# A scan stage and a mixing stage joined into one pipelined loop over chunks, with spills to DRAM

## The diff under test

The forward scan and the mixing stage become one loop of steps. Step cc does chunk cc of the scan, the transposes of y of chunk cc-2, the projection of chunk cc-3, the residual of chunk cc-4, and the second norm and the transposes of chunk cc-5. The four last steps stand between feed-forward matmuls, after inner steps 1, 3, 5 and 7. The barriers are gone. z, B and C are stored to DRAM during the backward scan and read back per chunk; the mixed x is stored per chunk and read back at the end. The PSUM banks are dealt anew: scores, transposes of y and transposes ahead of the feed-forward part share one bank, the projection has one bank, and the scores are copied to SBUF by ScalarE. The two reciprocal roots per tile move from ScalarE (Ln, Exp) to GpSimd (pow). The modulation of h2 becomes separate VectorE instructions (two in each of eight steps of the loop, the rest in the feed-forward part). The SBUF layout changes with it.

```diff
+    z_d = nc.dram_tensor("z_spill", [128, 16 * 768], BF16, kind="Internal").ap()
+    bc_d = nc.dram_tensor("bc_spill", [128, 16 * 1024], BF16, kind="Internal").ap()
+    x1_d = nc.dram_tensor("x_mixed", [T, D], F32, kind="Internal").ap()
...
+        def pool_step(pool, cc):
+            if 6 <= cc <= LAST + 4:
+                pool_rstd_out(pool, cc - 4)
+            if 4 <= cc <= LAST + 2:
+                pool_rstdy(pool, cc - 2)
+            if cc < LAST:
+                pool_hmul(pool, cc)
+                if cc + 1 < LAST:
+                    pool_xw(pool, cc + 1, 0, (cc + 1) % 2)
+            if cc <= LAST:
+                pool.wait_ge(*off_v.at(cc, 1, 1))
+                pool.tensor_tensor(out=t1[cc % 2], in0=t1[cc % 2], in1=t2, op=ALU.add).then_inc(*off_s.inc(cc))
+            if 3 <= cc <= LAST + 1:
+                pool.wait_ge(*yva.at(cc - 1))
+                pool.wait_ge(*z_ld[(cc - 1) % 3].at(cc - 1))
+                y = yvs[(cc - 1) % 2]
+                pool.tensor_tensor(out=y, in0=y, in1=zr[(cc - 1) % 3], op=ALU.mult).then_inc(*yz.inc(cc - 1))
+            if 6 <= cc <= LAST + 4:
+                pool_rstd_ffn(pool, cc - 4)
+
         def pool_scan(pool):
...
+        def sp_spill(sp):
+
+            sp.dma_start(out=z_d, in_=z_tok.rearrange("p a b -> p (a b)")).then_inc(*z_st.landed())
+            sp.dma_start(out=bc_d, in_=BC.rearrange("p a b c -> p (a b c)")).then_inc(*bc_st.landed())
+            sp.wait_ge(*bc_st.at())
+            sp.wait_ge(*z_st.at())
...
+        def sp_scan(sp):
+            sp_bc(sp, 2)
+            sp_bc(sp, 3)
+            sp_z(sp, 2)
+            sp_z(sp, 3)
+            sp_x_again(sp, 2)
+            for cc in range(2, LAST + 6):
+                if cc + 2 <= LAST:
+                    sp_bc(sp, cc + 2)
+                    sp_z(sp, cc + 2)
+                if 2 <= cc - 4 <= LAST:
+                    sp_x_mixed(sp, cc - 4)
+                if 3 <= cc - 2 <= LAST:
+                    sp_x_again(sp, cc - 2)
+
...
         def pe_scores(pe, cc):
-            t0 = (cc - 2) * 128
-            if cc >= 4:
-                pe.wait_ge(*wmu.at(cc - 2, 3))
+
+            pe.wait_ge(*bc_ld[cc % 3].at(cc))
+            if cc >= 5:
+                pe.wait_ge(*ynT.at(cc - 3))
+            elif cc >= 3:
+                pe.wait_ge(*scp.at(cc - 1))
             for g in range(4):
-                ins = pe.matmul(PB(SC[cc % 2])[:, g * 128:(g + 1) * 128], lhsT=xbcBC[:, g, t0:t0 + 128], rhs=xbcBC[:, 4 + g, t0:t0 + 128],
+                ins = pe.matmul(PB(TB)[:, g * 128:(g + 1) * 128], lhsT=bcr[cc % 3][:, g, :], rhs=bcr[cc % 3][:, 4 + g, :],
                                 start=True, stop=True)
             ins.then_inc(*sco.inc(cc))
...
         def pe_ytr(pe, cc):
             pe.wait_ge(*nrm.at("yn", cc))
-            if cc + 2 < NCH:
-                pe.wait_ge(*hst.at(cc + 2, 0, 0))
+            if cc >= 5:
+                pe.wait_ge(*h2_a.at(cc - 3))
+                pe.wait_ge(*h2_v.at(cc - 3))
+            elif cc + 2 <= LAST:
+                pe.wait_ge(*scp.at(cc + 2))
             for j in range(6):
-                ins = pe.transpose(out=PBH(ST0)[:, j * 128:(j + 1) * 128], in_=yn[:, j * 128:(j + 1) * 128], identity=ident)
+                ins = pe.transpose(out=PBH(TB)[:, j * 128:(j + 1) * 128], in_=yn[:, j * 128:(j + 1) * 128], identity=ident)
             ins.then_inc(*ytr.inc(cc))
+
+        def pe_out(pe, c, nh):
+            i = c - 2
+            if (c, nh) == (2, 0):
+                pe.wait_ge(*wo_s.at(5))
+                pe.wait_ge(*wor_ld.at())
+            pe.wait_ge(*ynT.at(c))
+            if nh or c > 2:
+                pe.wait_ge(*omul.at(*((c, 0) if nh else (c - 1, 1))))
+            for k in range(8):
+                lt = YfT[:, k, i * 128:(i + 1) * 128] if k < 2 else hinB[:, i, (k - 2) * 128:(k - 1) * 128]
+                w = woutr if k < 2 and i >= 8 else wout
+                ins = pe.matmul(PB(OB), lhsT=lt, rhs=w[:, k, nh * 512:(nh + 1) * 512], start=(k == 0), stop=(k == 7))
+            ins.then_inc(*omm.inc(c, nh))
+
+        def pe_xtr2(pe, c):
+            pe.wait_ge(*ns.at(c))
+            if c + 5 <= LAST:
+                pe.wait_ge(*scp.at(c + 5))
+            elif c + 2 <= LAST:
+                pe.wait_ge(*ynT.at(c + 2))
+            else:
+                pe.wait_ge(*h2_a.at(c - 1))
+                pe.wait_ge(*h2_v.at(c - 1))
+            for j in range(8):
+                ins = pe.transpose(out=PBH(TB)[:, j * 128:(j + 1) * 128], in_=xs2[c % 2][:, j * 128:(j + 1) * 128], identity=ident)
+            ins.then_inc(*ntr.inc(c))
+
+        def pe_step(pe, cc):
+            if cc <= LAST:
+                pe_expo(pe, cc, 0)
+                pe_off(pe, cc, 0)
+            if 3 <= cc <= LAST + 1:
+                pe_y(pe, cc - 1, 2)
+            if cc <= LAST:
+                pe_expo(pe, cc, 1)
+            if 7 <= cc <= LAST + 5:
+                pe_xtr2(pe, cc - 5)
+            if cc <= LAST:
+                pe_off(pe, cc, 1)
+            if 3 <= cc <= LAST + 1:
+                pe_y(pe, cc - 1, 3)
+            if cc <= LAST:
+                pe_expo(pe, cc, 2)
+            if 5 <= cc <= LAST + 3:
+                pe_out(pe, cc - 3, 0)
+            if 4 <= cc <= LAST + 2:
+                pe_ytr(pe, cc - 2)
+            if cc <= LAST:
+                if cc < LAST:
+                    pe.wait_ge(*off_v.at(cc, 1, 1))
+                    pe_state(pe, cc, 0, cc % 2, ST)
+                pe_y(pe, cc, 0)
+                pe_expo(pe, cc, 3)
+            if 5 <= cc <= LAST + 3:
+                pe_out(pe, cc - 3, 1)
+            if cc <= LAST:
+                if cc < LAST:
+                    pe_scores(pe, cc + 1)
+                pe_y(pe, cc, 1)
 
...
         def pe_scan(pe):
             pe_bwd(pe)
             pe.wait_ge(*lr_ld.at("l", 3, 1))
             pe_scores(pe, 2)
...
+                    if hh == 0 and fc in tail_at:
+                        pe_step(pe, tail_at[fc])
...
+        def act_scores(act, cc):
+            act.wait_ge(*sco.at(cc))
+            if cc >= 4:
+                act.wait_ge(*wmu.at(cc - 2, 3))
+            act.activation(out=S_s[cc % 2], in_=PB(TB), func=AF.Identity).then_inc(*scp.inc(cc))
...
+        def act_step(act, cc):
+            if cc <= LAST:
+                act.wait_ge(*hst.at(cc - 1, 0, 1))
+                if cc > 2:
+                    act.wait_ge(*off_ps.at(cc - 1, 0))
+                act.activation(out=hF_bf, in_=hF[(cc - 1) % 2], func=AF.Identity).then_inc(*hin.inc(cc, 0))
+                act_expo(act, cc, 0)
+            if 4 <= cc <= LAST + 2:
+                act_yn(act, cc - 2)
+            if cc <= LAST:
+                act_expo(act, cc, 1)
+            if 7 <= cc <= LAST + 5:
+                act_h2(act, cc - 5)
+            if cc <= LAST:
+                act_expo(act, cc, 2)
+            if 6 <= cc <= LAST + 4:
+                act_nsq(act, cc - 4)
+            if 5 <= cc <= LAST + 3:
+                act_osq(act, cc - 3, 0)
+            if 4 <= cc <= LAST + 2:
+                act_ynT(act, cc - 2)
+            if cc <= LAST:
+                act_expo(act, cc, 3)
+            if 5 <= cc <= LAST + 3:
+                act_osq(act, cc - 3, 1)
+            if 3 <= cc <= LAST + 1:
+                act_ysq(act, cc - 1)
+            if cc < LAST:
+                act_scores(act, cc + 1)
...
+        def dve_omul(dve, c, nh):
+            half = slice(nh * 512, (nh + 1) * 512)
+            if c > 2:
+                dve.wait_ge(*res.at(c - 1))
+            dve.wait_ge(*osq.at(c, nh))
+            dve.tensor_tensor(out=tt[:, half], in0=PB(OB), in1=G1[:, half], op=ALU.mult).then_inc(*omul.inc(c, nh))
+
+        def dve_resid(dve, c):
+            dve.wait_ge(*ors.at(c))
+            dve.wait_ge(*omul.at(c, 1))
+            dve.wait_ge(*x_in[c % 3].at(c))
+            dve.scalar_tensor_tensor(out=xr[c % 3], in0=tt, scalar=ssa[:, c - 2, 3:4], in1=xr[c % 3], op0=ALU.mult,
+                                     op1=ALU.add).then_inc(*res.inc(c))
+
+        def dve_xs2(dve, c):
+            dve.wait_ge(*nrs.at(c))
+            if c >= 4:
+                dve.wait_ge(*ntr.at(c - 2))
+            dve.tensor_scalar(out=xs2[c % 2], in0=xr[c % 3], scalar1=ssb[:, c - 2, 1:2], scalar2=None, op0=ALU.mult).then_inc(*ns.inc(c))
+
...
+        def dve_step(dve, cc):
+            if 7 <= cc <= LAST + 5:
+                dve_xs2(dve, cc - 5)
+            if cc <= LAST:
+                dve_w(dve, cc, 0)
+            if 6 <= cc <= LAST + 4:
+                dve_resid(dve, cc - 4)
+            if cc <= LAST:
+                dve_off(dve, cc, 0)
+                dve_w(dve, cc, 1)
+            if 7 <= cc <= LAST + 5:
+                dve_h2(dve, cc - 5)
+            if cc <= LAST:
+                dve_off(dve, cc, 1)
+            if 3 <= cc <= LAST + 1:
+                dve_y(dve, cc - 1)
+            if cc <= LAST:
+                dve_w(dve, cc, 2)
+            if 5 <= cc <= LAST + 3:
```

(172 more changed lines are left out.)

223 lines of the change are left out of this document (88 added, 135 removed).

## The program it belongs to

```python
# per chunk of 128 tokens, 4 groups, 12 heads of 64, state 128; both directions
scores = einsum('bcqgn,bcsgn->bcqsg', Cq, Bq)
y_diag = einsum('bcqsg,bcqsgr,bcsgrp->bcqgrp', scores, decay, xq)
y_off  = einsum('bcqgn,bcgrpn,bcqgr->bcqgrp', Cq, h_in, exp(a_cs))
y = rms_norm((y_diag + y_off + xs * d_skip) * silu(z), g_ssd)
m = concat([fourier_mix(u_f), y]) @ w_out
x = x + gm * rms_norm(m, g_post_mix)
h = modulate(rms_norm(x, g_pre_ffn), shift, scale)
x = x + gf * rms_norm((silu(h @ w_gate) * (h @ w_up)) @ w_down, g_post_ffn)
```

## The kernel as it stood

| | us |
|---|---|
| median of 3 timed runs | 1238.15 (1237.1 to 1242.73) |
| the profiled execution, slowest core's span | 1235.8 (all cores 1225.8 to 1235.8) |
| TensorE matmul busy | 1065.8 (86%) |
| VectorE busy | 502.9 (41%) |
| ScalarE busy | 415.6 (34%) |
| GpSimd busy | 281.1 (23%) |
| bytes moved by the core's DMA queues | 91.70 MB |

### Its profile

How to read it: one execution, slowest core, us unless ns; L and a number is a source line. 1 busy time by engine, 2 the same in 40 slices (tenths; PEclk the granted TensorE clock), 3 DMA queues, 4 the chain that set the end, 5 groups by cost and what they waited for, 6 DMA issues and landing times.

```text
span 1235.8 us, 18113 instructions; the slowest of 8 cores (1225.8 to 1235.8 us)
## 1 busy us (share of the span) xinstructions
PE 1065.8 (86%) x5853; PEld 532.5 (43%) x5853; DVE 502.9 (41%) x858; ACT 415.6 (34%) x811; POOL 281.1 (23%) x346
## 2 busy tenths in 40 slices
PE   1389999979995569999987766999999999999997
PEld 1244555534454335454543333444444444444443
DVE  3342325565544866565655653222211044222034
ACT  3252224423443535555554574111111021111021
POOL 5020000001101655555541000111202231122101
PEclk9999999989996555555558897999999999999999
DMA  9949265166610000000306323556645489679412
GB/s 211 159 111 138 19 147 56 13 93 86 88 48 18 9 1 2 1 1 2 69 1 137 94 77 52 68 69 79 78 64 76 55 138 177 85 103 133 56 35 119
DMA packets 101584, 91.70 MB, mean 74 GB/s; under 512 B 20632, under 2 KB 90904, under 8 KB 101368
## 3 DMA queue, kind: packets, MB, share of 16 engines
q0 software_dynamic: 90240, 55.63, 35.2%
q1 hardware_dynamic: 11256, 34.93, 8.9%
HBM read 137.39 MB, written 8.78 MB: 118 GB/s over the span
## 4 chain that ended last, share of the span: by engine, by line
PE 71%; DMA 9%; DVE 6%; ACT 6%; issue 5%; POOL 2%; DVEq 0%; ACTq 0%; POOLq 0%; SPq 0%
PE ps L1065 12%; PE ps L1072 12%; PE ps L1097 9%; PE ps L762 7%; DMA arena<-w_in 5%; DMA arena<-w_ada 4%; PE ps L788 4%; PE ps L748 3%; PE ps L937 3%; PE ps L1113 3%; PE ps L936 3%; PE ps L1031 3%; PE ps L962 2%; DVE arena L1580 1%; DVE arena L1587 1%
## 5 line engine op out<-in xcount | busy, mean ns | idle before, releaser
L1065 PE MATMUL ps<-arena 128*128 128x512 bf16 x704 | 168.0, 382 | 4.3 <-SPq L656 3.3
L1072 PE MATMUL ps<-arena 128*128 128x512 bf16 x704 | 166.6, 379 | 0.0
L762 PE MATMUL ps<-arena 128*128 128x512 bf16 (+3 forms) x664 | 143.0, 365 | 15.0 <-DMA arena<-w_in 12.0
L1721 DVE TENSOR_TENSOR arena<-arena,ps 128x512 bf16<-128x512 bf16 x88 | 60.5, 688 | 233.3 <-PE ps L1072 233.3
L1366 ACT ACTIVATE arena<-ps 128x512 bf16<-128x512 f32 x88 | 52.5, 597 | 243.8 <-PE ps L1065 243.8
L1097 PE MATMUL ps<-arena 128*128 128x512 bf16 x528 | 117.8, 383 | 4.1 <-DVE arena L1732 3.1
L1065 PEld LDWEIGHTS ps<-arena 128*128 128x128 bf16 x704 | 69.0, 98 | 88.6 <-issue 6.7
L1072 PEld LDWEIGHTS ps<-arena 128*128 128x128 bf16 x704 | 69.0, 98 | 83.6 <-issue 0.8
L762 PEld LDWEIGHTS ps<-arena 128*128 128x128 bf16 (+1 forms) x664 | 64.5, 99 | 82.6 <-issue 20.8
L1268 ACT ACTIVATE arena<-ps 128x384 bf16<-128x384 f32 x128 | 61.2, 492 | 88.9 <-PE ps L937 88.7
L1602 DVE TENSOR_TENSOR arena<-arena,ps 128x768 bf16<-128x768 bf16 x64 | 61.1, 954 | 73.8 <-ACT arena L1268 73.4
(11 more groups left out here) (184 smaller groups left out, 1478.3 us busy)
## 6 DMA issues: line engine op xcount, KB each, us to landing
arena<-x SPq DMA_DIRECT2D x32, 512.0 KB, 4.8
arena<-w_ada POOLq DMA_DIRECT2D x12, 1024.0 KB, 12.4
arena<-w_gate POOLq DMA_DIRECT2D x22, 512.0 KB, 6.9
arena<-w_up POOLq DMA_DIRECT2D x22, 512.0 KB, 8.9
arena<-w_down POOLq DMA_DIRECT2D x44, 256.0 KB, 5.1
out<-arena SPq DMA_DIRECT2D x16, 512.0 KB, 2.8
arena<-w_in POOLq DMA_DIRECT2D x16, 256.0 KB, 9.7
arena<-dftc SPq DMA_DIRECT2D x8, 256.0 KB, 5.5
```

Source lines behind the costliest of these rows:

```text
L762: ins = pe.matmul(PB(pa)[0:wc, 0:ntok], lhsT=w[:, k, 0:wc], rhs=rhs, start=(k == 0), stop=(k == 7))
L1065: ins = pe.matmul(PB(gb), lhsT=wgs[n % 2][:, k, fi * 128:(fi + 1) * 128], rhs=h2T[:, k, tok0:tok0 + 512], start=(k == 0), stop=(k == 7))
L1072: ins = pe.matmul(PB(ub), lhsT=wus[n % 2][:, k, fi * 128:(fi + 1) * 128], rhs=h2T[:, k, tok0:tok0 + 512], start=(k == 0), stop=(k == 7))
L1721: dve.tensor_tensor(out=hT[:, fc, tg * 512:(tg + 1) * 512], in0=sg[tg], in1=PB(1 if tg == 0 else 3), op=ALU.mult).then_inc(*hid.inc(hh, fc ...
```

## Expected

The prediction took TensorE's clock to decide the merged loop, expecting it full most of the time at 15 us per chunk: 1238 - 68 (loop 245 instead of 313) + 15 (feed-forward part) = 1185 us, range 1150 to 1250.

## On the chip

Change in run time: +2.8%.

| | before | after |
|---|---|---|
| median of timed runs | 1238.06 us | 1274.14 us |
| profiled execution, slowest core's span | 1235.8 us | 1268.7 us |
| first feed-forward matmul, in the span | 761.69 us | 747.48 us |
| feed-forward part to the end | 474.1 us | 521.2 us |
| moved by the core's DMA queues | 91.70 MB | 123.19 MB |

The change makes the kernel slower: ratio 1.0275, 95% interval 1.025 to 1.03. The two profiles close: the feed-forward part begins 14.2 us earlier and lasts 47.1 us longer, 32.9 us together, which is the difference of the spans.

The account below looks back on a forecast made before the run.

Parts of the forecast that it names:

- The scan and the mixing stage: Forward scan plus mixing: about 313 us before; as one loop 16 x 15 + 5 = 245 us, 68 less.
- the clock decides: Merged loop: VectorE and ScalarE near 11.6 us per chunk, TensorE about 10 at full clock, so TensorE's clock decides.
- full most of the time: Merged loop: projection bursts recur every chunk with little idle time, so TensorE's full clock was expected mostly.
- the 15 us: Merged loop: time per chunk, with full clock mostly, in-order waits and one bank each for projection and transposes.
- about 11.6 us per chunk: Merged loop: VectorE 7.5 plus 4.1 us per chunk, ScalarE 6.7 + 4.2 + 0.6 us, both near 11.6.
- The last projections and their drain: Feed-forward part: the last two projections and their drain, between feed-forward matmuls, cost TensorE 15 us.
- The spills: Spilled 7.3 MB: mostly hidden under the backward scan; filling and spills together add 5 us to the loop.
- The named way to the other side: Loop clock stays at half: chunk 19.5 us, loop 317, nothing saved, kernel 1257 us; slower by over 0.5%: 0.17.

## Looking back

### Why the prediction was wrong

The forecast was 1185 us, 53 us faster; the kernel went from 1238 to 1274 us, 36 us slower. The main cause is the order of work in each engine's own list. Each engine waits in order, and the merged loop put work that was not urgent ahead of work that TensorE waits for. Two swaps show it, each made alone on the changed kernel: with VectorE emptying the off-diagonal product before the decay product and the residual the kernel took 1240.74 us, 0.9988 of the kernel before and 36 us less than the changed kernel, by the ratios, each taken against the kernel before on the same chip; with GpSimd's part of each last step ahead of its weight loads it took 1260.19 us, 14 us less. The mixed x read back beside the output stores cost about 14 us more: without 12 of the 16 reads the kernel took 1263.36 us.

- The scan and the mixing stage were put at 313 us, joined at 245 us. The first number is the trace's. The second failed: the loop ran from the first exponent at 445.7 us to 747.48, 302 us, because a chunk took 20.42 us and not 15. Of the 5.4 us, 3.4 were the wait of TensorE on VectorE's order: with VectorE's off-diagonal product first the chunk was 17.04 us. About 1.5 more were the half clock in one place, and about 0.6 remain.
- The forecast said that the clock decides, and that it would be full most of the time. The second part failed: the clock was granted 0.64 in the loop, and in every chunk the first half of the projection ran at the half clock (3.52 us) and the second at the full one (1.85 us). The first part was too strong: the order of work cost more. With VectorE's new order and four extra matmuls per chunk the granted clock was 0.91, and still the kernel took 0.9996 of the kernel before, against 0.9988 with the new order alone. The first projection half, which stands on the chain, was still at 3.3 us there. In the few chunks of that run in which this half ran at the full clock (1.90 us), the chunk took 15.6 us and its neighbours 17.4 and 17.6. So the half clock in this place costs 1.5 to 2 us per chunk, and the 15 us would have been nearly right with both the order and the clock as assumed. Extra matmuls on the changed kernel, with its old order, gained 15 us. The Trainium skill, page "TensorE: Matmul & The Clock Gate", section "What's actually happening", says that the throttled level is the default and that activity lifts it; the alternation of 3.52 and 1.85 us in every chunk agrees.
- VectorE and ScalarE were put at about 11.6 us per chunk. For VectorE this was mis-sized: in the run with the new order and the extra matmuls it was busy 13.7 us per chunk, and ScalarE 10.5. Operations that lengthen beside GpSimd account for about that much: one decay product of the four went from 0.95 to 2.11 us and the residual from 1.28 (in a stage where GpSimd idled) to 2.49, 2.4 us per chunk together. The decay product read its scores from PSUM before and took 953 to 956 ns each of 64 times, also beside GpSimd's products; from SBUF it takes up to 2257. The Trainium skill, page "GPSIMD Engine Reference", section "1. Specifications", says that GpSimd shares its SBUF interfaces with VectorE and that VectorE instructions with two SBUF inputs contend with it. The trace agrees: the two that lengthen have two SBUF inputs, while VectorE's off-diagonal product, which reads one of its two inputs from PSUM, took 1.00 to 1.02 us for its two parts, alone and beside GpSimd's product of 1.47 us in the kernel with the new order. The rows look like turns in which the one that starts first keeps its time: a decay product that began 0.13 us ahead of a GpSimd product took 0.99 us, and GpSimd's took 2.35 instead of 1.64. Moving the scores to SBUF was the part of the change that made the decay product one of these; this is read from the rows, and no run put the scores back.
- In-order waits were in the 15 us as an allowance, with no wait named. Busy times per engine were summed and the largest taken. What set the chunk was a chain across three lists: ScalarE's cast of the state, TensorE's off-diagonal product, the two tasks ahead in VectorE's list, its eviction.
- The last projections and their drain were to cost TensorE 15 us in the feed-forward part. Mis-sized: the four gaps took 30.7 us, and moved in one piece ahead of the feed-forward part the four steps took 28.6 us, the kernel 1273.55 us. The 15 us are near TensorE's own work there: in the first gap of 13.95 us its operations are 0.61, 1.89, 0.49 and 3.57 us long, and the rest is waiting.
- The spills were to be mostly hidden under the backward scan. Right for z, B and C: the forward scan began at 445.7 us, no later than the 449.13 of before. Wrong by omission for the mixed x, which the forecast's 7.3 MB left out: by the shapes it adds 16.8 of the 31.5 MB that the queues moved more. Its reads fall where outputs are stored and weights are fetched, and TensorE then waited 9 to 14 us; without 12 of the 16 reads these waits were gone.
- The named way to the other side, the half clock throughout and 1257 us, was near the time for the wrong reason. It gave the feed-forward part 15 us where it lost 47, and the loop a chunk of 19.5 us from TensorE's work alone, while the measured 20.42 come in large part from waits, at a clock between the levels.

The three edits that gained 36, 14 and 14 us were not run together; their sum would bring 1274 us to about 1210, and that is a sum and not a measurement. The feed-forward part's 47.1 us are 30.7 for the gaps, 11.5 for the weights, and about 5 that were not traced to a cause; the gate matmuls right behind the first two gaps, 2.73 and 2.99 us in place of 1.73, are 2.3 of them.

### What to carry to other kernels

When stages are merged into one loop, write down for every wait of the bottleneck engine what stands ahead of the awaited operation in the other engine's list, and put evictions that free a bank first; a sum of busy times per engine misses all of it. Work put between the matmuls of a later stage is hidden only if the other engines' shares of it can start before TensorE arrives, so look for an instruction in their lists that waits for TensorE itself. Before raising a clock, look at the clock of the pieces that stand on the chain, and not at the average: here 0.91 instead of 0.70 gained nothing that could be measured, because the one long piece on the chain stayed at the half clock, and where it did not, the chunk was 1.8 us shorter.

### What the runs showed of the hardware

- The same VectorE product, both inputs in SBUF, took 0.95 us alone and 2.11 us beside two GpSimd products, the first of which had started before it; with one input in PSUM it took 0.95 us in all 64 cases; the fp32 residual 1.28 and 2.49 us. GpSimd's own product of 1.47 us became 2.19.
- The clock rose and fell once in every chunk: 0.50 in the projection's first half at 532.9 us, 1.00 from 538.8, 0.50 again from 545.8, after a stretch of 1.64 us up to 544.12 in which TensorE was idle.
- With the reordered VectorE list, the chunk followed the clock of one projection half: 15.6 us with 1.90, 17.1 with 3.3, 17.4 with 3.57 us.
- Under full DMA engines a 512 KB weight load took 25.2 and 26.6 us in the chains of two cores, where the median of the kernel is 8.9 us.
